# First pair of v on raw f32 weights, a shorter norm chain, and another order of scores and gelu in a decoder step

## The edit

The first pair of v (chunks 0 and 1) takes its weights from `raw` as they land, in plain f32, times gained but not yet normalised x (`x_g`); VectorE multiplies that pair by the spread 1/rms on its way out. These two chunks are neither rounded nor given a remainder. The squares of x are folded by VectorE before TensorE sums them, the variance comes ahead of any remainder on VectorE, and the spread's matmuls sit behind the first products. Normalised x goes to a tile of its own, `x_n`. The load of the previous block's x comes two chunks later. Scores are at pairs u+0, 2, 5, 8 in place of u+0, 3, 6, 9; the transposes and the values stay where they were, and the decode steps that are counted from the scores come a pair sooner. Gelu of u goes from pair u+4 to u+9; the product with `mix` goes from GpSimd at u+5 to VectorE at u+10, the copy from u+6 to u+11 and the split of a from the end of u+7 to the end of u+11, the last pair ahead of oa.

```diff
-SCORES = [FIRST["u"] + 3 * g for g in range(NG)]
-TURN_P = [p + 4 for p in SCORES]
+SCORES = [FIRST["u"] + n for n in (0, 2, 5, 8)]
+TURN_P = [FIRST["u"] + n for n in (4, 7, 10, 13)]
+GELU_U = SCORES[-1] + 1
+WHOLE_PAIRS = 1
+WHOLE = 2 * WHOLE_PAIRS
...
 # SyncE
                 if c >= RAW:
-                    sp.wait_ge(lo_ready, c - RAW + 1)
+                    if c - RAW < WHOLE:
+                        sp.wait_ge(chunk_used, c - RAW + 1)
+                    else:
+                        sp.wait_ge(lo_ready, lows(c - RAW))
...
-                if c == 2:
+                if c == 4:
                     sp.dma_start(xp[:, :, :], x_prev).then_inc(xp_in, 16)
...
 # ScalarE
-            for c in range(3):
-                high(c)
             for n in range(KT // 2):
                 ks = slice(2 * n, 2 * n + 2)
                 act.wait_ge(x_g_ready, n + 1)
-                copy(x_cat[:, ks, 0, :], x_g[:, ks, :]).then_inc(x_hi, 1)
-            for c in range(3, split_by(-1)):
+                copy(x_cat[:, ks, 0, :], x_n[:, ks, :]).then_inc(x_hi, 1)
+            for c in range(WHOLE, split_by(-1)):
                 high(c)
             def take_out(p):
+                if p < WHOLE_PAIRS:
+                    return
...
+                if p == GELU_U + 2:
+                    act.wait_ge(a_ready, 1)
+                    copy(a_cat[:, :, 0, :], u[:, :, :], X_SCALE).then_inc(a_hi, 1)
...
-                if p == FIRST["ga"]:
+                if p == GELU_U:
                     act.wait_ge(added, FIRST["ga"])
                     nc.scalar.activation(u[:, :, :], u[:, :, :], ACT.Gelu_apprx_tanh).then_inc(u_gelu, 1)
-                if p == FIRST["ga"] + 2:
-                    act.wait_ge(a_ready, 1)
-                    copy(a_cat[:, :, 0, :], u[:, :, :], X_SCALE).then_inc(a_hi, 1)
...
 # VectorE
                 tt(x_g[:, ks, :], x[:, ks, :], gain_s[:, G1, ks].unsqueeze(2).to_broadcast([P, KH, TT]), ALU.mult).then_inc(x_gained, 1)
-            rest(0)
+                dve.wait_ge(x_squared, half + 1)
+                k = half * KH
+                tt(x_sq[:, k:k + 2, :], x_sq[:, k:k + 2, :], x_sq[:, k + 2:k + 4, :], ALU.add).then_inc(x_folded, 1)
             variance(0, B_STAT)
-            rest(1)
...
             def add(p):
+                if p < WHOLE_PAIRS:
+                    dve.wait_ge(chunk_used, LAST_CHUNK[p] + 1)
+                    dve.wait_ge(rstd_b_ready, 1)
+                    tt(dest(p), ps[:, slot(p):slot(p) + 2, 0:TT], rstd_b[:, :].unsqueeze(1).to_broadcast([P, 2, TT]),
+                       ALU.mult).then_inc(added, 1)
+                    return
...
+                if p == GELU_U + 1:
+                    dve.wait_ge(mix_s_ready, 1)
+                    dve.wait_ge(u_gelu, 1)
+                    tt(u[:, :, :], u[:, :, :], mix[:, :, :], ALU.mult).then_inc(a_ready, 1)
...
-                if p == FIRST["ga"] + 3:
+                if p == GELU_U + 2:
                     dve.wait_ge(a_hi, 1)
                     rest_of(a_cat[:, :, 1, :], u[:, :, :], a_cat[:, :, 0, :]).then_inc(a_split, 1)
                     to_16(a_16[:, :, :], a_cat[:, :, 0, :]).then_inc(a_16_ready, 1)
...
 # GpSimd
-                if p == FIRST["ga"] + 1:
-                    pool.wait_ge(mix_s_ready, 1)
-                    pool.wait_ge(u_gelu, 1)
-                    two(u[:, :, :], u[:, :, :], mix[:, :, :], ALU.mult).then_inc(a_ready, 1)
...
 # TensorE
             for half in range(2):
-                pe.wait_ge(x_squared, half + 1)
-                sums(0, x_sq, B_STAT, range(half * KH, (half + 1) * KH), KT - 1)
-            spread(0, B_STAT)
+                pe.wait_ge(x_folded, half + 1)
+                sums(0, x_sq, B_STAT, (half * KH, half * KH + 1), KH + 1)
+            def whole(c, k):
+                for j in range(2):
+                    last = mm(ps[:, slot(c // 2) + j, 0:TT], raw[:, c % RAW, k % KH, j * P:(j + 1) * P], x_g[:, k, :],
+                              start=(k == 0), stop=(k == KT - 1))
+                if k % KH == KH - 1:
+                    last.then_inc(chunk_used, 1)
+            for c in range(WHOLE):
+                pe.wait_ge(w_in[c % RAW], 16)
+                pe.wait_ge(x_gained, c % 2 + 1)
+                for k in range(c % 2 * KH, (c % 2 + 1) * KH):
+                    whole(c, k)
+                    if c == 0 and k == 0:
+                        spread(0, B_STAT)
```

More of the change, by code:

```diff
@@ L117, in highs, with lows @@
     by_vector = sum(high_by_vector(n) for n in range(c + 1))
-    return c + 1 - by_vector, by_vector
+    return c + 1 - WHOLE - by_vector, by_vector
+def lows(c):
+    return c + 1 - WHOLE
 class Chain:
@@ L191, in build_step @@
         vn = place("vn", [P, D], F32, r_sq)
+        x_n = place("x_n", [P, KT, TT], F32, r_sq)
         sq_2 = place("sq_2", [P, KT, TT], F32, r_sq)
@@ L295, in build_step @@
         low_out, added = sem("low_out"), sem("added")
+        x_folded = sem("x_folded")
         x_squared, x_g_ready, prev_ss, prev_var, prev_rstd = (sem(n) for n in ("x_squared", "x_g_ready", "prev_ss", "prev_var", "prev_rstd"))
@@ L542, in _ @@
                 p, p_next = pair_end(c), pair_start(c)
-                if c == 2:
+                if c == 3:
                     act.wait_ge(xp_gained, 1)
                     copy(xp_hi[:, :, :], xp_g[:, :, :]).then_inc(xp_high, 1)
-                if c == 3:
+                if c == 4:
                     nc.scalar.activation(xp_sq[:, :, :], xp[:, :, :], ACT.Square).then_inc(xp_squared, 1)
@@ L624, in normed @@
                 ks = slice(2 * n, 2 * n + 2)
-                tt(x_g[:, ks, :], x_g[:, ks, :], spread_of(B_STAT).unsqueeze(1).to_broadcast([P, 2, TT]), ALU.mult).then_inc(x_g_ready, 1)
+                tt(x_n[:, ks, :], x_g[:, ks, :], spread_of(B_STAT).unsqueeze(1).to_broadcast([P, 2, TT]), ALU.mult).then_inc(x_g_ready, 1)
             def x_low(n):
@@ L629, in x_low @@
                 dve.wait_ge(x_hi, n + 1)
-                tt(x_cat[:, ks, 1, :], x_g[:, ks, :], x_cat[:, ks, 0, :].bitcast(F32), ALU.subtract).then_inc(x_split, 1)
+                tt(x_cat[:, ks, 1, :], x_n[:, ks, :], x_cat[:, ks, 0, :].bitcast(F32), ALU.subtract).then_inc(x_split, 1)
             normed(0)
@@ L636, in _ @@
             x_low(1)
+            keep_spread(0, B_STAT, W_SCALE)
             normed(3)
@@ L641, in _ @@
             to_16(x_16[:, KH:KT, :], x_cat[:, KH:KT, 0, :]).then_inc(x_16_ready, 1)
-            for c in range(2, low_by(-1)):
+            for c in range(WHOLE, low_by(-1)):
                 rest(c)
@@ L647, in add @@
                 stage, j = STAGE_OF[p], p - FIRST[STAGE_OF[p]]
-                dve.wait_ge(low_out, p + 1)
+                if p < WHOLE_PAIRS:
[4 more added lines that the diff above has]
+                    return
+                dve.wait_ge(low_out, p + 1 - WHOLE_PAIRS)
                 if stage == "up" and j >= TMP:
@@ L674, in relu_scaled @@
                 if n == 0:
-                    dve.wait_ge(rstd_b_ready, 1)
+                    dve.wait_ge(rstd_b_ready, 2)
                 if n >= RELU:
@@ L1021, in keys_values_before @@
                     c = c0 + half
-                    pe.wait_ge(lo_ready, c + 1)
+                    pe.wait_ge(lo_ready, lows(c))
                     for i in range(KH):
@@ L1035, in between @@
                     pe.wait_ge(x_g_ready, KT // 2)
+                    pe.wait_ge(rstd_b_ready, 1)
                     for k in range(KT):
@@ L1181, in _ @@
             for half in range(2):
-                pe.wait_ge(x_squared, half + 1)
-                sums(0, x_sq, B_STAT, range(half * KH, (half + 1) * KH), KT - 1)
-            spread(0, B_STAT)
-            for c, (p, half) in enumerate(CHUNKS):
+                pe.wait_ge(x_folded, half + 1)
[13 more added lines that the diff above has]
+                        spread(0, B_STAT)
+            for c, (p, half) in list(enumerate(CHUNKS))[WHOLE:]:
                 if half == 0:
```

## The program it belongs to

```python
xn = rmsnorm(x, ln1_g)
u, v, q, k, va, ga, gb = split(xn @ w_in)          # u, v also through gelu
a = u * (tril(W_s) @ rmsnorm(v) + b)               # per chunk of 128 positions, 8 groups
b = sink_attend(q, k, va)                          # 16 heads, 4 kv heads, window 128, ALiBi, sinks
h = sigmoid(ga) * (a @ w_oa) + sigmoid(gb) * (b @ w_ob)
x = x + h @ w_out
x = x + relu(rmsnorm(x, ln2_g) @ w_up)**2 @ w_down
y = rmsnorm(x, lnf_g)
```

## Where the time went without the edit

| what | before |
|---|---|
| time, median of 3 runs | 282.73 us (282.2 to 283.59) |
| profiled execution | 283.12 us, span of the slowest core (core 3) 281.4 us |
| PE busy | 256.7 us (91%) |
| DVE busy | 234.4 us (83%) |
| ACT busy | 204.5 us (73%) |
| POOL busy | 62.4 us (22%) |
| DMA | 73.07 MB, mean 260 GB/s |
| ACT busy in 80 to 100 and in 100 to 120 us | 19.94 and 19.94 us of 20 |
| PE busy in 15 to 20, 20 to 25, 25 to 30 us | 3.48, 5.00, 4.17 us of 5 |
| granted clock in 112 to 119, 119 to 126, 126 to 133 us | 1.00, 0.59, 0.67 |

### One profiled run, no edit

One profiled execution on the slowest core, in us unless ns is written; L12 is line 12 of the kernel. 1 busy time (PEld: TensorE's weight loads), 2 busy tenths in 40 slices (PEclk: granted clock), 3 DMA queues, 4 the chain that ended last, 5 costly groups with the idle time before them and its releaser, 6 DMA issues.

```text
span 281.4 us, 6273 instructions; the slowest of 8 cores (274.0 to 281.4 us)
## 1 busy us (share of the span) xinstructions
PE 256.7 (91%) x2434; PEld 241.6 (86%) x2434; DVE 234.4 (83%) x358; ACT 204.5 (73%) x331; POOL 62.4 (22%) x81
## 2 busy tenths in 40 slices
PE   3278999999999999799999997999999999999972
PEld 3268999899897988589999986999999999999971
DVE  1379969779997999864999969999999999989912
ACT  4468675685999999954856786767998969676600
POOL 3220080091005300012400020021442222053511
PEclk9999988999889999957988997998888899889997
DMA  6989999997878477993877673999999998999202
GB/s 174 308 293 277 327 300 290 317 334 197 294 225 307 181 240 245 294 293 103 280 264 217 230 274 97 299 321 348 335 328 319 291 336 276 293 339 358 108 0 76
DMA packets 21389, 73.07 MB, mean 260 GB/s; under 512 B 3024, under 2 KB 3408, under 8 KB 21360
## 3 DMA queue, kind: packets, MB, share of 16 engines
q1 hardware_dynamic: 21216, 72.66, 79.2%
q10 hardware_dynamic: 144, 0.02, 0.0%
HBM read 71.86 MB, written 1.06 MB: 259 GB/s over the span
## 4 chain that ended last, share of the span: by engine, by line
PE 78%; DVE 9%; issue 4%; ACT 3%; DMA 3%; POOL 1%; SPq 0%; POOLq 0%; DVEq 0%; ACTq 0%
PE ps L1202 44%; PE ps L1209 21%; DVE w_lo L582 5%; DMA raw<-weights 3%; PE ps L998 2%; PE ps L1096 2%; ACT w_hi L385 1%; PE ps L1078 1%; ACT x_cat L385 1%; PE ps L1025 1%; PE ps L1026 1%; PE ps L1029 1%; PE ps L1068 1%; PE ps L1037 1%; POOL rstd L889 1%
## 5 line engine op out<-in xcount | busy, mean ns | idle before, releaser
L582 DVE SCALAR_TENSOR_TENSOR w_lo<-raw,w_hi 128x1024 f16<-128x1024 f32 x132 | 165.9, 1279 | 6.7 <-ACT w_hi L385 6.3
L385 ACT ACTIVATE w_hi<-raw 128x1024 fp32r<-128x1024 f32 x129 | 133.5, 1050 | 21.3 <-DMA raw<-weights 20.9
L1202 PE MATMUL ps<-x_cat,w_hi 128*128 128x260 f32 x608 | 98.7, 309 | 2.7 <-DVE x_cat L630 1.5
L1202 PEld LDWEIGHTS ps<-x_cat,w_hi 128*128 128x128 f32 x608 | 84.4, 207 | 5.0 <-issue 3.2
L1209 PE MATMUL ps<-x,w_lo 128*128 128x130 f16 x608 | 52.0, 233 | 1.9 <-DVE w_lo L582 1.9
L1209 PEld LDWEIGHTS ps<-x,w_lo 128*128 128x128 f16 x608 | 37.9, 103 | 5.7 <-DVE w_lo L582 2.1
L385 ACT ACTIVATE low_sums<-ps 128x260 f32<-128x260 f32 x54 | 20.1, 373 | 30.3 <-PE ps L1209 30.3
L1202 PE MATMUL ps<-r_cat,w_hi 128*128 128x260 f32 x256 | 40.0, 301 | 0.0
L1202 PEld LDWEIGHTS ps<-r_cat,w_hi 128*128 128x128 f32 x256 | 34.1, 199 | 0.0
L919 POOL TENSOR_TENSOR r_cat<-relu,r_cat 128x260 fp32r<-128x260 f32 x16 | 15.1, 948 | 35.7 <-ACT r_cat L385 35.6
L1209 PE MATMUL ps<-r,w_lo 128*128 128x130 f16 x256 | 21.1, 227 | 0.0
(11 more groups left out here) (184 smaller groups left out, 305.9 us busy)
## 6 DMA issues: line engine op xcount, KB each, us to landing
raw<-weights SPq DMA_DIRECT2D x132, 512.0 KB, 6.6
x<-x_own SPq DMA_DIRECT2D x2, 260.0 KB, 3.3
y_out<-y SPq DMA_DIRECT2D x2, 260.0 KB, 2.1
xp<-x_prev SPq DMA_DIRECT2D x1, 512.0 KB, 11.6
mix_w<-sgu_t SPq DMA_DIRECT2D x1, 512.0 KB, 8.1
mix_b<-sgu_b SPq DMA_DIRECT2D x1, 512.0 KB, 12.1
kv_out<-kv SPq DMA_DIRECT2D x1, 260.0 KB, 6.0
kt_dec<-cache_kt SPq DMA_DIRECT2D x1, 128.0 KB, 4.8
```

What stands on the lines that cost most here:

```text
L385: return nc.scalar.activation(dst, src, ACT.Copy, scale=scale)
L582: stt(out=w_lo[:, c % RING], in0=raw[:, c % RAW], scalar=W_SCALE, in1=w_hi[:, c % RING].bitcast(F32), op0=ALU.mult, op1=ALU.subtract).then ...
L1202: mm(ps[:, slot(p) + j, 0:2 * TT], w_hi[:, c % RING, i, j * P:(j + 1) * P], x_[:, k, :, :].rearrange("p a t -> p (a t)"), start=(k == 0), ...
```

## Timing with the edit

Change in run time: +2.5%.

The kernel became slower: 288.74 us (median of 4 runs) against 283.16 us before, ratio 1.0249 with a 95% interval of 1.0192 to 1.0306. The forecast was 276.8 us.

What follows compares the result with a forecast made beforehand. The prediction saw TensorE held at the start until the norm is known, and at the seam into oa by saturated ScalarE. It summed 282.7 - 4.7 (start) - 1.2 (seam) = 276.8 us, range 273.0 to 280.3.

Steps and rivals of the forecast that it cites:

- The first steps of the start: Kernel start: first two chunks run raw from about 10.1 to 13.3 us, rsqrt at about 8, chunk 3 ends at 19.6.
- this lead of 4 to 5 us: Kernel start: chunk 3's products end at 19.6 us instead of about 24.6, all of it counted as gain on TensorE's path.
- the start's sum: Kernel start: sooner normalised x and fewer residuals on VectorE save 4 to 5 us, entered as 4.7 us in the total.
- Net of the start: Kernel start: 4.7 us taken off the total for the earlier first products and norm.
- The stop ahead of the last transposes: Seam into oa: TensorE's 2.6 us standstill, while ScalarE does a table load and sigmoid before a bank-freeing copy, should go.
- The new stop ahead of oa: Seam into oa: a's split ends about 5 us after gb's last pair, some 3.5 covered; new stop 1 to 2 us.
- The strongest way to the other side: At oa, a arrives 5 us late, the clock dips longer, DMA waits eat the start's gain: 284 us; slower given 0.04.
- Net of the middle: Seam into oa: old stop gone, new stop added, most of the dip stays; net gain about 1 us, summed as 1.2.
- The table load as a gain: Seam into oa: with the Exps together, one table load of 1.28 us leaves saturated ScalarE (19.94 of 20 us).

## Afterwards

### Why the prediction was wrong

**Main cause.** The kernel went from 283.16 to 288.74 us because the change made TensorE stand still at two places, and its clock fell behind each: 3.6 to 9.4 us ahead of the sums of the previous block's squares, and 6.5 us ahead of stage oa. Both stops come from program order on ScalarE and VectorE, the first together with weights that land late, and not from work that was added. Undoing just these two orders (gelu and split of a back to early pairs, rounding of weights less far ahead at the start) brought the whole change to 280.88 us, against 282.88 before on that chip. Each was also undone by itself. With only the start of the change the kernel took 284.84 us, and 281.84 us with the rounding less far ahead. With only the middle of the change (scores, gelu and split of a) it stood 0.9% over before, and 1.1% under it with gelu, product and split early.

- *The first steps of the start: right in time, one price at half.* The forecast took 0.175 us for a plain f32 product of 130 columns. That is one record, and the trace has two for each product: 8 transposes gave the 16 records it was read from, and the 16 products of the first pair gave 32, 5.9 us in all, 0.37 us each. They started at 8.33 us for a forecast of 10.1 and ended at 15.3 for 13.3. The rsqrt started at 8.65 us for a forecast of about 8. Chunk 3's products ended at 18.6 us (median of the cores), 5.6 us sooner than before, for a forecast of 19.6 us and 4 to 5 us sooner. So the time was met there with a wrong price under it.
- *That this lead of 4 to 5 us is "all on TensorE's path, since from there on TensorE stays nearly full": the step that failed.* TensorE's lead was 5.6 us at chunk 3's end, 1.9 at chunk 5's, and a lag of 2.1 us when it came to the sums of the previous block's squares. It ran into two things that the change had not moved along with it. The add that frees the first bank stood behind four remainders (6.33 us) on VectorE, which held TensorE for 3.3 us on the slowest core. And the squares of the previous block's x stood on ScalarE behind the rounding of chunks whose weights had not landed; the change had made this worse, as the squares went from the fourth chunk's turn to the fifth's. TensorE waited 3.6 to 9.4 us for those squares, where before it waited at most 1.9 us.
- *The clock behind the idle time: left out of the start's sum.* In the changed kernel the granted clock was 0.50 from 28 to 40 us on the slowest core, which is the level of 1.2 GHz; the 16 sums took 3.6 us instead of 1.9. The Trainium skill says, in "TensorE: Matmul & The Clock Gate", "What's actually happening", that the throttled state is the default and that activity releases it. The trace agrees: the clock was still 1.00 behind the first stop of 3.3 us, fell in the second one, of 9.4, and came back to 1.00 only after TensorE had worked again. With 26 products of no use put into the gap, the five cores that they covered needed 17.0 us in the median from the sums to the second add of kv, and the cores without filler, whose clock fell, 20.4: about 3.4 us, more than the 2.1 us by which the sums were late.
- *Net of the start: forecast 4.7 us gained, measured 1.15% (about 3 us) lost* when only the start was changed (284.84 against 282.37 us). Rounding the weights two chunks less far ahead took 3.0 us back (281.84 us). Late landings are a part of it too: with the filler, three cores still waited 1.5 to 4.0 us and the kernel's time did not fall (286.07 us).
- *The stop ahead of the last transposes: right.* It was 2.6 us and is gone, and one table load less is in ScalarE's row, as forecast.
- *The new stop ahead of oa, forecast at 1 to 2 us: right place, wrong size, 6.5 us.* The changed split of a comes behind gb's last pair. The forecast counted only take-out, add, one remainder and the split (1.23 us) behind gb's last pair, and took the product (1.23) and the copy (1.07) as done by then. They were not: gelu's table load (1.28), gelu (1.07), a copy (1.00) and four scalings (1.69) delayed the carrying out of gb's third pair to 120.39 us, 3.6 us after TensorE was through with it, and the whole chain through two engines began only there. It ended 8.8 us behind gb's last product where about 5 was forecast, and the products to cover it took 2.5 us where 3.5 was forecast. The strongest way to the other side named this, a late a with a longer dip, at 284 us.
- *Net of the middle: forecast 1.2 us gained, measured 0.92% lost* (283.79 against 282.37 us, with the start of before). It is made of two parts of opposite sign that the forecast had not split. The middle with gelu back at its early pair took 280.25 us against 282.88, 1.1% faster; the late gelu costs 2 points on top of that.
- *The table load as a gain.* It was 1.28 us of a saturated engine, and saving it by moving gelu late cost more than it gave. The Trainium skill gives, in "ScalarE: Activation LUTs", "What ACT_TABLE_LOAD costs", about 1283 ns for the load itself and about 1380 ns for a drain, 2.66 us for a switch. The load took 1.28 us here as well, but no drain shows around it: the work before it ended at 114.65 us, the load ran from 114.67 to 115.95, and gelu started at 115.97. The measurement decides.

Open: how much of the 1.1% belongs to the sooner scores, since that kernel also moves a product to VectorE and splits a a pair earlier. What the trace shows is where it is won. The 2.6 us stop ahead of the last transposes and the half clock behind it are gone (4.7 us between oa's first two adds instead of 8.5), at the price of a 2.4 us stop in ga with 3 to 4 us of half clock on seven of eight cores. The decode products stand ahead of oa's first pair there; whether that removes the stop was not separated.

### What to carry to other kernels

Before crediting an earlier start, follow the gain to the next two or three waits of the engine that starts earlier, and read the program order of every engine that serves it: work whose input is long there can stand behind work that waits for a transfer. A chain that crosses two in-order engines several times must be dated from the moment when the later engine really gets to its first link, not from the end of the products that feed it. And price each new stop of TensorE with the half clock that can follow: at the start it cost a core about 3.4 us here, more than the 2.1 us by which the stop made TensorE late.

### What had not been expected of the hardware

The same stop need not have the same clock behind it. In the kernel with the start of before, the sooner scores and gelu early, a stop of 2.4 us ahead of the same transposes was followed by 3 to 4 us at 0.50 on seven cores and by none on core 1. In the whole change with gelu early and the rounding less far ahead, the same 2.4 us stop left the clock at 1.00 on five cores (0, 2, 3, 5 and 6) and was followed by 0.50 on three. What tells them apart was not looked for.

The cores of one chip differ in when the same weights land: with only the start changed and the 26 filling products the wait for the squares was 0 on five cores and up to 4.0 us on another. The latest core sets the time, so a remedy that covered the wait on five of eight cores did nothing for the kernel.
